# A decoder layer on eight cores: front order q, kv, q, kv, values beside scores in the T units, and eight smaller rearrangements

## The chip, the cores and the metric

One Trainium2 chip, one program on 8 of its cores (two dies of four). The time is the device time of the slowest core in microseconds, the median of three runs. Lower is better.

## What is computed

One step of a hybrid decoder layer in float32, for 1024 prompt tokens of width 1024 and 8 sample tokens (one for each core):

```python
h = rmsnorm(x, g_pre_mix); proj = h @ w_in           # u | q k v o | i f gates | xq | 3 branch gates
y_pool = pool_mix(u, ...)                            # causal means of 2, 4, 8, 16 tokens, minus the token
hm, C, n, m = mlstm_chunkwise(q, k, v, ig, lf, C0, n0, m0)   # 4 heads, exp input gate, sigmoid forget gate
mk, mv = memory_kv(mem, g_mem, w_mem_kv)             # rmsnorm(mem) @ w_mem_kv, 256 memory tokens
y_x = memory_attention(xq, mk, mv)
merged = g0 * (y_pool @ w_br_pool) + g1 * (sigmoid(o) * hm @ w_br_mlstm) + g2 * (y_x @ w_br_xattn)
x = x + rmsnorm(merged @ w_out, g_post_mix)
x = x + rmsnorm(square(relu(rmsnorm(x) @ w_ff1)) @ w_ff2, g_post_mlp)
```

Outputs are x for both groups, the pool buffers, the states C, n and m, and the memory's keys and values.

## The kernel before

**Work of a core.** Each core owns 128 prompt tokens (16 out of each block of 128: `OWN` = 8 blocks of `RUN` = 16) and one sample token, padded to `N` = 130 columns. Activations lie transposed, features on partitions. All cores read the same weights. They come from memory as slabs of 128 x 1024 floats (512 KB) into a ring of nine buffers `slab_raw` (`RING`). A full tile (`full_tile`, L617) multiplies the eight 128 x 128 blocks of a slab by 130 columns in plain float32, two matmul instructions for each block.

**Units.** `unit_order` (L47) writes out by hand the order of the work: `no` (sum of squares of the own tokens), `q`, `kv` (the memory's keys and values), `nm` and `nh` (norms of memory and halo tokens), `xq`, `g` (gates), `xs`, `xt`, `xo` (softmax of the memory attention), `u`, `yp` (pooling), `k` (keys folded into queries), `X` (scores of all tokens against the own queries), `tr`, `ac`, `bc` (transposes and broadcasts of the gate rows), `T` (context of scores and tokens, and the state), `o`, `p`, `x`, `v`, `m` (branches), `out`, `vb` (broadcast of the sample's values for its state), `zs` (norm after `out`), `C` (the final state), `f1`, `f2`, `fs`. TensorE, ScalarE, VectorE and GpSimd each loop over these units in this order. Each unit has one of four PSUM slots (`SLOTS`, two banks each); TensorE waits for the slot of four units earlier to be freed, by a count in `s_free`. SP issues the slabs in order, each when the slab nine earlier has been used.

**Split products.** Slabs of the kinds `kv`, `X` and `T` (`SPLIT`) are split: ScalarE writes the rounded high part (`slab_hi`, L893), VectorE the rest over the raw slab (`slab_lo`, L1109), a few slabs ahead (`AHEAD`, `LOW_AHEAD`). The moving side is split as well (`mem_hl`, `score_hi` and `score_lo`, `wv_hl`); the products high x high, high x low and low x high are added in PSUM (`three_products`, L607 and L608, or three matmuls, L795 to L797).

**Front.** SP loads `vec` (gains), `x_own`, the slabs 0 and 1, `mem`, then slab 4 ahead of 2, 3 and 5 to 8, and the halo tokens `x_halo` (L416 to L425). ScalarE squares `x_own` for `no`, and then writes the eight `mem_hl`; VectorE writes the low parts, and later `hn` (the normed own tokens, L1475). GpSimd adds the squares of `mem` and `x_halo` (`add_squares`, L480 and L482) for `nm` and `nh`.

**Rows.** VectorE scans the gate rows (5 x 1024) into `row_b`, `row_a`, `row_m`, `row_w` (L1344 to L1348). Unit `ac` (L775) transposes them in 32 pieces.

**T units.** For each of eight slabs of tokens `T` runs through the eight token blocks s: three matmuls of `WIDTH[s]` = 512 - 64 s columns into bank 0 (own queries of block s and later; four heads x 16), then eight `three_products` with the scaled values `wv_hl` (260 and 130 columns) into bank 1. ScalarE takes `ctx` and one half of the state, VectorE adds the other half. Between the T units stand small ones for the sample token: `ds` (16 tiny matmuls on its cached keys `ck`, L716), `dt`, `db`, `dp`, `do` (16 on its cached values `cv`, L732). `ck` and `cv` are loaded from ScalarE's queue (L1050, L1051) behind the eviction of gate unit 10; `ds`, behind T1, waits for both.

**Tail.** `out_3`, then `vb` (two broadcasts of 512 columns), `zs`, `C` (two full tiles on `state_f`), then `f1`. The norm's chain behind `zs` is: ScalarE's square root, VectorE's reciprocal (L1438), and two multiplications and additions that give `x1_g` (named `x_g` in the rows; L1443, L1444), which `f1` needs. VectorE's part of `C` copies and scales `c_out`, and then adds the eight `state_t` (L1106), which frees the slot of `vb`; `f1_1` has that slot. At the end `w_f` is stored in two halves of four tiles.

## Time and profile before

| | us |
|---|---|
| median of three runs | 452.9 |
| lowest and highest run | 451.66, 464.65 |
| device time of the profiled execution | 451.65 |
| its span on the slowest core (core 2) | 450.1 |
| shortest span of a core (core 6) | 443.6 |
| TensorE busy (core 2) | 425.7, 95% |
| VectorE, ScalarE, GpSimd busy | 187.2, 117.4, 67.2 |
| moved | 102.94 MB, mean 229 GB/s |

The span runs from a core's first to its last instruction; the device time of the same execution is 1.55 us longer. Engines in the rows: PE is TensorE's matmuls, PEld its weight loads, DVE VectorE, ACT ScalarE, POOL GpSimd, SP the queue of the loads. Times are in us from the span's start. Ends of matmuls are modelled, so starts are the better guide.

### The profile page before, as it was taken

To read this page: it belongs to the slowest core of one execution; us is meant where nothing else is said; L and a number is where in the kernel's file an instruction comes from. 1 tells how busy PE (TensorE), PEld (TensorE's weight loads), DVE (VectorE), ACT (ScalarE), POOL (GpSimd) and SP (SyncE) were. 2 spreads that over 40 slices of the span, in tenths; PEclk is the share of its full clock that TensorE was granted. 3 is DMA by queue.
4 is the path that set the end of the run, shared out by engine and by line. 5 is a ranking of instruction groups with operands and counts; after the bars stand their busy time and mean duration, and the time that the engine had idled before them with its cause. 6 is when DMAs were issued, how large, how long until landed. Compare 5 with 4: busy or idle time off the path is not lost.

```text
span 450.1 us, 9333 instructions; the slowest of 8 cores (443.6 to 450.1 us)
## 1 busy us (share of the span) xinstructions
PE 425.7 (95%) x3432; PEld 415.5 (92%) x3432; DVE 187.2 (42%) x381; ACT 117.4 (26%) x231; POOL 67.2 (15%) x67
## 2 busy tenths in 40 slices
PE   4699999989999999999999999999889999999993
PEld 3598999989999989999999999999789999999993
DVE  1686686599953628632207224211722222000003
ACT  2655005475444216672113000004200000000010
POOL 0130762100000040440003000441320000000000
PEclk9799999999999989988999999999989999999998
DMA  7999998762584757992225887889649888898831
GB/s 170 342 302 287 325 288 250 226 156 94 150 258 141 244 158 196 240 312 77 93 95 185 286 277 219 280 292 302 209 159 295 303 281 288 296 300 294 283 147 47
DMA packets 30726, 102.94 MB, mean 229 GB/s; under 512 B 5724, under 2 KB 5852, under 8 KB 30300
## 3 DMA queue, kind: packets, MB, share of 16 engines
q1 hardware_dynamic: 30396, 101.31, 71.2%
q10 hardware_dynamic: 288, 1.05, 0.8%
q8 instruction: 29, 0.48, 0.5%
q14 instruction: 13, 0.11, 0.1%
HBM read 99.51 MB, written 2.83 MB: 227 GB/s over the span
## 4 chain that ended last, share of the span: by engine, by line
PE 81%; DVE 6%; DMA 6%; issue 3%; ACT 2%; SPq 1%; DVEq 0%; POOL 0%; ACTq 0%; POOLq 0%
PE psum L617 38%; PE psum L871 13%; PE psum L607 5%; DMA cv<-cv 3%; PE psum L708 3%; DMA slab_raw<-w_stream 3%; PE psum L754 3%; PE psum L755 3%; PE psum L756 3%; PE psum L608 2%; PE psum L795 2%; PE psum L796 2%; PE psum L797 2%; DVE state_t L1106 1%; PE psum L810 1%
## 5 line engine op out<-in xcount | busy, mean ns | idle before, releaser
L617 PE MATMUL psum<-x_g,slab_raw 128*128 128x130 f32 x576 | 70.0, 285 | 7.7 <-DMA slab_raw<-w_stream 4.5
L617 PEld LDWEIGHTS psum<-x_g,slab_raw 128*128 128x128 f32 x576 | 69.2, 201 | 8.2 <-issue 8.2
L617 PE MATMUL psum<-hn,slab_raw 128*128 128x130 f32 x640 | 74.8, 279 | 0.0
L617 PEld LDWEIGHTS psum<-hn,slab_raw 128*128 128x128 f32 x640 | 74.1, 194 | 0.6 <-issue 0.5
L871 PE MATMUL psum<-f,slab_raw 128*128 128x130 f32 x512 | 57.5, 275 | 0.0
L871 PEld LDWEIGHTS psum<-f,slab_raw 128*128 128x128 f32 x512 | 57.4, 190 | 0.0
L1109 DVE TENSOR_TENSOR slab_lo<-slab_raw,slab_hi 128x1024 fp32r<-128x1024 f32 x24 | 30.2, 1268 | 11.1 <-ACT slab_hi L893 5.8
L893 ACT ACTIVATE slab_hi<-slab_raw 128x1024 fp32r<-128x1024 f32 x24 | 25.2, 1055 | 8.1 <-DMA slab_raw<-w_stream 8.1
L754 PE MATMUL psum<-key_hl,slab_hi 128*128 128x256 f32 (+6 forms) x88 | 27.1, 308 | 0.0
L755 PE MATMUL psum<-key_hl,slab_hi 128*128 128x256 f32 (+6 forms) x88 | 27.1, 308 | 0.0
L756 PE MATMUL psum<-key_hl,slab_lo 128*128 128x256 f32 (+6 forms) x88 | 27.0, 307 | 0.0
L1151 DVE COPY f_t<-psum 128x260 f32<-128x260 f32 x16 | 6.8, 428 | 41.2 <-PE psum L617 41.2
L607 PE MATMUL psum<-mem_hl,slab_hi 128*128 128x512 f32 x64 | 22.9, 399 | 0.0
L795 PE MATMUL psum<-score_hi,slab_hi 128*128 128x512 f32 (+3 forms) x64 | 21.3, 333 | 0.0
L796 PE MATMUL psum<-score_lo,slab_hi 128*128 128x512 f32 (+3 forms) x64 | 21.3, 333 | 0.0
L797 PE MATMUL psum<-score_hi,slab_lo 128*128 128x512 f32 (+3 forms) x64 | 21.2, 331 | 0.0
L1151 DVE COPY w_f<-psum 128x260 f32<-128x260 f32 x3 | 1.3, 429 | 41.1 <-PE psum L871 41.1
L608 PE MATMUL psum<-mem_hl,slab_lo 128*128 128x256 f32 x64 | 18.1, 283 | 0.0
L940 ACT ACTIVATE w_sq<-w_f 128x260 f32<-128x260 f32 x3 | 1.3, 419 | 62.6 <-DVE w_f L1151 62.6
L1372 DVE TENSOR_TENSOR state_f<-psum,half 128x130 f32<-128x130 f32 x8 | 2.4, 294 | 36.0 <-ACT half L988 36.0
L754 PEld LDWEIGHTS psum<-key_hl,slab_hi 128*128 128x128 f32 x88 | 16.6, 189 | 0.3
L755 PEld LDWEIGHTS psum<-key_hl,slab_hi 128*128 128x128 f32 x88 | 16.6, 189 | 0.2
(306 smaller groups left out, 697.1 us busy)
## 6 DMA issues: line engine op xcount, KB each, us to landing
slab_raw<-w_stream SPq DMA_DIRECT2D x176, 512.0 KB, 5.2
mem<-mem SPq DMA_DIRECT2D x2, 512.0 KB, 11.4
o_kv<-kv_t SPq DMA_DIRECT2D x1, 1024.0 KB
state_t<-state_t SPq DMA_DIRECT2D x1, 1024.0 KB, 8.7
slab_raw<-w_own SPq DMA_DIRECT2D x2, 512.0 KB, 4.9
o_C_s<-state_t SPq DMA_DIRECT2D x1, 1024.0 KB
gv_raw<-gv SPq DMA_DIRECT2D x1, 552.0 KB, 18.1
x_own<-x_own SPq DMA_DIRECT2D x2, 260.0 KB, 5.1
```

The source lines that it names most:

```text
L607: pe.matmul(out[:, 0:2 * width], hi(n, c), moving, start=first, stop=False)
L608: return pe.matmul(out[:, 0:width], lo(n, c), moving[:, 0, :], start=False, stop=last)
L617: last = pe.matmul(bank(u, e)[:, 0:width], b["slab_raw"][:, n % RING, P * c:P * c + P], moving(k), start=k == 0, stop=k == blocks - 1)
L754: pe.matmul(out, hi(n, k), key_hi, start=first, stop=False)
L755: pe.matmul(out, hi(n, k), key_lo, start=False, stop=False)
L756: last = pe.matmul(out, lo(n, k), key_hi, start=False, stop=end)
L795: pe.matmul(out, hi(n, s), b["score_hi"][:, cols], start=first, stop=False)
L796: pe.matmul(out, hi(n, s), b["score_lo"][:, cols], start=False, stop=False)
L797: pe.matmul(out, lo(n, s), b["score_hi"][:, cols], start=False, stop=end)
L871: last = pe.matmul(bank(u, e)[:, 0:N], b["slab_raw"][:, m % RING, P * k:P * k + P], b["f"][:, KD * c + k, :], start=c == 0 and k == 0, sto ...
L893: act.activation(b["slab_hi"][:, i % HI_RING, :], b["slab_raw"][:, n % RING, :], ACT.Copy).then_inc(s_hi, 1)
L1109: dve.tensor_tensor(out, full, high.bitcast(F32), ALU.subtract).then_inc(sem_, 1)
```

## The change

- *Front:* the units go `q_0`, `kv_0`, `q_1`, `kv_1`, `nm`. `vec` and slab 0 are issued from ScalarE's queue; SP issues `x_own`, slab 1, `mem`, then the slabs 2 to 8. The first slab of `kv_0` is split in two halves, and TensorE starts behind the first. VectorE writes `hn` before the low parts of `mem`. `add_squares` moves from GpSimd to VectorE (behind `q_1`, and in `kv_1`).
- *Token blocks:* the own tokens lie in descending order of blocks, so that each `WIDTH[s]` begins at column 0; in `key_hl` the values' columns stand ahead of the keys. The pooled copy `edge` becomes two copies.
- *T units:* `wv_hl` goes. The values' high and low parts lie beside the scores in `score_hi` and `score_lo`; a block has one width of 130 + `WIDTH[s]`, cut at 450 columns (bank 1 up to there, bank 0 behind). ScalarE takes `state_f` straight from PSUM. `ds` and `do` go; their tiny matmuls stand in T1 and T6, and T1 begins with the wait for the caches. GpSimd's low parts of the values are waited for at the start of T0.
- *`ac`:* waits for `row_m` and transposes `row_b`, `row_a`, `row_m`, and then `row_w`.
- *Tail:* `vb` stands ahead of `out_0`. `zs` begins with the second half (blocks 0 to 3) of the first tile of `C`. `c_out` is scaled in the copy. `Y_PARTS` parts the last store in 5 and 3 tiles.

```diff
-    units = [("no",), ("q", 0), ("q", 1), ("kv", 0), ("nm",), ("kv", 1), ("kv", 2), ...
+    units = [("no",), ("q", 0), ("kv", 0), ("q", 1), ("kv", 1), ("nm",), ("kv", 2), ...
-    sample = {1: [("ds",)], 2: [("dt",)], 3: [("db",)], 4: [("dp",)], 5: [("do",)]}
+    sample = {2: [("dt",)], 3: [("db",)], 4: [("dp",)]}
-    units += [("out", i) for i in range(4)] + [("vb",), ("zs",), ("C",)]
+    units += [("vb",)] + [("out", i) for i in range(4)] + [("zs",), ("C",)]
+Y_PARTS = (slice(0, 5), slice(5, 8))
+BANK_ONE = N + LATE_BLOCKS * BLOCK_COLS
...
-            sp.dma_start(b["vec"][:, :], d["vecs"]).then_inc(s_vec, 16)
             for e in range(2):
                 sp.dma_start(b["x_own"][:, 4 * e:4 * e + 4, :], ...
-            slab(0)
             slab(1)
             for e in range(2):
                 sp.dma_start(b["mem"][:, 4 * e:4 * e + 4, :], ...
-            for n in (4, 2, 3, 5, 6, 7, 8):
+            for n in (2, 3, 4, 5, 6, 7, 8):
...
+            act.dma_start(b["vec"][:, :], d["vecs"]).then_inc(s_vec, 16)
+            act.dma_start(b["slab_raw"][:, 0, :], d["w_stream"][0]).then_inc(s_slab[0], 16)
...
+            def add_squares(t, ready, sem_):
+                dve.wait_ge(*ready)
+                dve.tensor_tensor(t[:, 0:4, :], t[:, 0:4, :], t[:, 4:8, :], ALU.add).then_inc(sem_, 1)
+                dve.wait_ge(sem_, 1)
+                dve.tensor_tensor(t[:, 0:2, :], t[:, 0:2, :], t[:, 2:4, :], ALU.add).then_inc(sem_, 1)
...
                 elif kind == "ac":
-                    pe.wait_ge(*summed(("tr",)))
-                    for e, row in enumerate(("row_a", "row_w", "row_m", "row_b")):
+                    pe.wait_ge(s_row_m, 1)
+                    for e, row in ((3, "row_b"), (0, "row_a"), (2, "row_m"), (1, "row_w")):
+                        if row == "row_w":
+                            pe.wait_ge(*summed(("tr",)))
...
                 elif kind == "T":
                     pe.wait_ge(*low_ready(n))
+                    if name[1] == 1:
+                        pe.wait_ge(s_cache, 32)
+                    elif name[1] == KD - 2:
+                        pe.wait_ge(*summed(("dp",)))
+                    if name[1] == 0:
+                        pe.wait_ge(s_wv_lo, 2)
                     for s in range(BLOCKS):
...
-                        out = bank(u, 0)[:, BLOCK_COLS * s:COLS]
-                        pe.matmul(out, hi(n, s), b["score_hi"][:, cols], start=first, stop=False)
-                        pe.matmul(out, hi(n, s), b["score_lo"][:, cols], start=False, stop=False)
-                        pe.matmul(out, lo(n, s), b["score_hi"][:, cols], start=False, stop=end)
-                    if name[1] == 0:
-                        pe.wait_ge(s_wv_lo, 1)
-                    for s in range(BLOCKS):
-                        last = three_products(bank(u, 1), n, s, b["wv_hl"][:, s, :, :], N, s == 0, s == BLOCKS - 1)
+                        if s >= 4:
+                            for at in (2 * s - 8, 2 * s - 7):
+                                if name[1] == 1:
+                                    sample_scores(u, at)
+                                elif name[1] == KD - 2:
+                                    sample_values(u, at)
+                        whole_width = N + WIDTH[s]
+                        for e, since, until, end in ((1, 0, min(whole_width, BANK_ONE), s == BLOCKS - 1), (0, BANK_ONE, whole_width, s == 2)):
+                            if since >= until:
+                                continue
+                            out, cols = bank(u, e)[:, 0:until - since], slice(AT[s] + since, AT[s] + until)
+                            pe.matmul(out, hi(n, s), b["score_hi"][:, cols], start=s == 0, stop=False)
+                            pe.matmul(out, hi(n, s), b["score_lo"][:, cols], start=False, stop=False)
+                            last = pe.matmul(out, lo(n, s), b["score_hi"][:, cols], start=False, stop=end)
...
                 elif kind == "C":
-                    pe.wait_ge(s_state_g, 1)
-                    for e in range(2):
-                        full_tile(u, e, n + e, lambda k: b["state_f"][:, k, :]).then_inc(s_pe, 1)
+                    state_tile(u, 0, n, range(KD // 2, KD)).then_inc(s_pe, 1)
+                    state_tile(u, 1, n + 1, range(KD)).then_inc(s_pe, 1)
...
                 elif kind == "zs":
+                    pe.wait_ge(s_state_g, 1)
+                    pe.wait_ge(s_free[(u + 1) % SLOTS], (u + 1) // SLOTS)
+                    state_tile(u + 1, 0, SLAB_FIRST[u + 1], range(KD // 2))
                     pe.wait_ge(s_z_sum, 2)
...
-    tokens = (np.arange(BLOCKS)[:, None] * P + RUN * c + np.arange(RUN)).reshape(-1)
+    tokens = (np.arange(BLOCKS)[::-1, None] * P + RUN * c + np.arange(RUN)).reshape(-1)
```

## Rows read from the trace of the kernel before

**Rows 1.** The page's 40 slices of core 2: granted clock in tenths

```profile
PEclk9799999999999989988999999999989999999998
```

**Rows 2.** Cores: span and mean granted clock

```profile
core 2: 450.1 us, clock 0.974
...
core 6: 443.6 us, clock 0.989
```

**Rows 3.** TensorE's waits on core 2: us in total, times, longest

```profile
PE psum L617 <- DMA slab_raw<-w_stream: 4.5, 1, 4.5
...
PE psum L775 <- DVE row_w L1348: 0.7, 1, 0.7
```

**Rows 4.** Windows of core 2: busy of PE, PEld, DVE, ACT, POOL; clock; DMA

```profile
18.60:20.00 1.40, 1.35 (x6) 1.39 (x7) 1.23 (x2) 1.40 (x3) 0.00 (x0) 0.50 0.96 301
```

**Rows 5.** Timeline of core 2, front: start, us, engine, line, operation

```profile
14.51 3.30 ACT L907 ACTIVATE mem_hl<-mem,vec 128x256 fp32r<-128x256 f32 x8 [3.44 <-DMA mem<-mem]
15.13 3.26 DVE L1106 SCALAR_TENSOR_TENSOR mem_hl<-mem,vec,mem_hl 128x256 fp32r<-128x256 f32 x8 [6.58 <-ACT mem_hl L907]
...
18.64 6.42 PE L617 MATMUL psum<-x_g,slab_raw 128*128 128x130 f32 x32 [4.46 <-DMA slab_raw<-w_stream]
...
20.87 2.35 POOL L480 TENSOR_TENSOR mem_sq<-mem_sq 128x1024 f32<-128x1024 f32 x1 [17.62 <-DVE slab_lo L1109]
20.92 4.56 DVE L1475 TENSOR_TENSOR hn<-x_g,r_own 128x520 f32<-128x520 f32 x2
```

**Rows 6.** Windows of core 0, behind unit `ac`

```profile
160.00:163.00 3.00, 3.00 (x15) 3.00 (x15) 1.87 (x6) 0.44 (x2) 1.38 (x2) 0.50 0.16 60
```

**Rows 7.** Timeline of core 2, TensorE, unit T3

```profile
207.33 0.48 PE L795 MATMUL psum<-score_hi,slab_hi 128*128 128x512 f32 x1
...
208.11 0.36 PE L795 MATMUL psum<-score_hi,slab_hi 128*128 128x448 f32 x1
...
208.71 0.34 PE L795 MATMUL psum<-score_hi,slab_hi 128*128 128x384 f32 x1
...
210.34 0.24 PE L795 MATMUL psum<-score_hi,slab_hi 128*128 128x128 f32 x1
...
210.64 0.24 PE L795 MATMUL psum<-score_hi,slab_hi 128*128 128x64 f32 x1
...
210.95 0.37 PE L607 MATMUL psum<-wv_hl,slab_hi 128*128 128x260 f32 x1
...
212.92 0.39 PE L737 MATMUL psum<-dec_e,ones 1*128 1x12 f32 x2
```

**Rows 8.** Issue of `cv` and first T0 matmul (core 2); landing on cores 2, 6

```profile
182.30 0.57 ACTq L1051 DMA_DIRECT2D cv<-cv x1
...
185.11 0.48 PE L795 MATMUL psum<-score_hi,slab_hi 128*128 128x512 f32 x1
...
DMA to landing us min/median/max: 14.3/14.3/14.3
...
DMA to landing us min/median/max: 12.2/12.2/12.2
```

**Rows 9.** Timeline of core 2, tail, and one window of it

```profile
301.29 13.22 PE L617 MATMUL psum<-merged,slab_raw 128*128 128x130 f32 x116 [0.42 <-POOL merged L588]
...
314.35 1.88 PE L834 MATMUL psum<-v_diag,ones 128*128 128x512 f32 x4
...
316.97 3.74 PE L617 MATMUL psum<-state_f,slab_raw 128*128 128x130 f32 x32
...
321.13 0.70 DVE L1444 TENSOR_TENSOR x_g<-x_g,x_own_g 128x520 f32<-128x520 f32 x1
...
324.24 3.21 DVE L1106 SCALAR_TENSOR_TENSOR state_t<-psum,dec_n,state_t 128x256 f32<-128x256 f32 x8
...
327.82 2.51 PE L617 MATMUL psum<-x_g,slab_raw 128*128 128x130 f32 x10 [2.93 <-DVE state_t L1106]
...
328.00:332.00 4.00, 4.00 (x22) 4.00 (x23) 0.33 (x1) 0.00 (x0) 2.21 (x2) 0.60 0.14 53
```

More of the change, by code:

```diff
@@ L138 @@
 SCORES = sum(WIDTH)
+LATE_BLOCKS = 5
+BANK_ONE = N + LATE_BLOCKS * BLOCK_COLS
+PAIR_STRIDE = 2 * N + COLS + BLOCK_COLS
+SECOND = N + COLS
+AT = [PAIR_STRIDE * s if s < 4 else SECOND + (PAIR_STRIDE - BLOCK_COLS) * (7 - s) for s in range(BLOCKS)]
+WV_PLACE = [s if s < 4 else 11 - s for s in range(BLOCKS)]
+VALUES_AND_SCORES = SECOND + 4 * (PAIR_STRIDE - BLOCK_COLS)
 def split_range(done, u, ahead):
@@ L710, in _ @@
                     last.then_inc(s_pe, 1)
-                elif kind == "ds":
-                    pe.wait_ge(s_cache, 32)
-                    for m in range(2):
-                        for h in range(HEADS):
-                            at = 2 * (HEADS * m + h)
-                            last = pe.matmul(bank(u, 0)[:, at:at + 2], b["ck"][:, h, P * m:P * (m + 1)], b["xq_f"][:, h, DEC:N], start=True, stop=True)
-                    last.then_inc(s_pe, 1)
                 elif kind == "dt":
-                    pe.wait_ge(*summed(("ds",)))
+                    pe.wait_ge(s_dec_s, 1)
                     for m in range(2):
@@ L727, in _ @@
                     last.then_inc(s_pe, 1)
-                elif kind == "do":
-                    pe.wait_ge(*summed(("dp",)))
-                    for h in range(HEADS):
-                        for m in range(2):
-                            last = pe.matmul(bank(u, 0)[:, 2 * h:2 * h + 2], b["cv"][:, m, h * P:(h + 1) * P], b["dec_pt"][:, HEADS * m + h, :],
-                                             start=m == 0, stop=m == 1)
-                    last.then_inc(s_pe, 1)
                 elif kind == "db":
@@ L752, in _ @@
                             out = bank(u, e)[:, 0:until - since]
-                            key_hi, key_lo = (b["key_hl"][:, k, i, c0 + since:c0 + until] for i in range(2))
+                            key_hi, key_lo = (b["key_hl"][:, k, i, since:until] for i in range(2))
                             pe.matmul(out, hi(n, k), key_hi, start=first, stop=False)
```

195 lines of the change are left out of this document (116 added, 79 removed).

## Prediction

> **What bounds the kernel now.** I began with the page's 40 slices and the table of cores. TensorE works in nearly every slice, and its granted clock dips in the second one, near 160 us, near 200 us and near 325 us [rows 1]. The cores differ by 6.5 us: core 2 needs 450.1 us at a mean clock of 0.974, core 6 needs 443.6 us at 0.989 [rows 2]. So the kernel is a stream of matmuls, and what can be gained is idle time of TensorE, matmul time itself, and stretches at the half clock. Next I read TensorE's waits: 4.5 us for a slab in the front, 0.7 us for `row_w` [rows 3], 0.4 us for `merged` and 2.9 us for `state_t` in the tail [rows 9]. The other engines count only where TensorE waits for them. All sums are for core 2 of the profiled execution: span 450.1 us, device time 451.65 us, so 1.55 us lie around the span. The median of the three runs is 452.9 us, 1.25 us above it.
>
> What the half clock costs: 32 matmuls of 130 columns take 3.74 us at the full clock [rows 9] and 6.42 us in `q_1`, behind the wait in the front, where the clock stands at 0.50 [rows 4, 5]. One such stretch costs 2.7 us.
>
> **Front.** Before, `q_0` is followed by a wait of 4.5 us for slab 2, until 18.64 [rows 3, 5]. Afterwards `kv_0` is second, and needs `mem`, both halves of its split, and a slab. ScalarE's eight `mem_hl` start at 14.51 and last 3.30 us, VectorE's eight end at 18.39 [rows 5]. They run back to back at 0.41 us each, so the landing of `mem` sets their start, not the engines. `vec` and slab 0 leave SP's queue, where `mem` stands behind them, which lets `mem` be issued up to 1 us sooner; but the same bytes are still ahead of it. Behind the last `mem_hl` (17.8 or up to 1 us earlier) comes half a split of 512 columns on ScalarE, at most 0.8 us (two of the 0.41), and half a subtraction on VectorE, 0.7 us (520 columns take 0.70 [rows 9]). `kv_0` then starts at 18.3 to 19.3, where `q_1` started at 18.64. The work behind is the same, in another order. I take 0, with ends -1 and +1. The half clock stays, as the gap stays. The four sums of `add_squares` go to VectorE: on GpSimd the first took 2.35 us [rows 5]; on VectorE, at 0.70 us for 520 columns, they are 1.4 + 0.7 + 0.7 + 0.35 = 3.2 us. Ahead of it VectorE gains: the two `hn` took 4.56 us beside GpSimd's sum [rows 5] against 0.70 us for one operation of the same size in the tail [rows 9]. Behind `add_squares` on VectorE stand the low halves for `kv_2`; TensorE has `kv_1` in front of it as cover. If that cover is gone, the cost is one of these operations, 1 us.
>
> **The row transposes.** `ac` waits 0.7 us for `row_w` [rows 3]. Afterwards it starts with `row_b`, `row_a` and `row_m`, which are ready one operation earlier; `row_w` is ready before the last eight transposes. Gain 0.7. Whether the half clock behind it (0.50 over 160 to 163 us on core 0 [rows 6]) goes as well is open. The idle time shrinks, 32 transposes and 16 tiny matmuls stay. I take no gain; the other end is 2.7. The Trainium skill (TensorE: Matmul & The Clock Gate, Part 4: PE-mode transpose) says that transposes don't count as busy time for the clock; by that rule the stretch stays low and the gain is 0.7 alone, as I take it, and if it failed here the sum would be up to 2.7 us lower.
>
> **The eight T units, matmul time.** Now each token block costs three matmuls of its score width, then eight pairs on T's values. From the starts [rows 7]: 448 columns 0.60 us for three, 384 to 192 columns 1.63 us together, 128 columns 0.30, 64 columns 0.31, the values 1.97; the first block (512) 0.78. Sum 5.59 us. Afterwards the values are 130 columns ahead of the scores: widths 642, 578, 514, 450, 386, 322, 258, 194, cut at 450. Four pieces of 450 cost 4 x 0.60, the rests of 192, 128 and 64 cost 0.3 each (a matmul no longer gets cheaper there, as 128 and 64 columns cost the same), 386 to 194 cost 1.63. With 0.18 for the start and the join to the next unit that is 2.40 + 0.91 + 1.63 + 0.18 = 5.12. Columns are the same, matmuls are 33 for 40. Gain 0.47 a unit, 3.7 us over eight. The ends are 2.5 and 4.5. The 16 tiny matmuls of `ds` and of `do` move into T1 and T6; each still loads its weights, so I take 0 for them. ScalarE has one copy more for each unit and VectorE none: hidden under 5 us of matmuls.
>
> **The wait that is added.** T1 now begins with a wait for `ck` and `cv`, which so far only `ds`, behind T1, needed. ScalarE still issues them behind gate unit 10. On core 2 `cv` is issued at 182.30 and lands 14.3 us later, at 196.6; on core 6 it takes 12.2 [rows 8]. T0 starts at 185.11 [rows 8], 2.8 us behind the issue, and T1 is due 5.1 us later, 7.9 us behind the issue. So TensorE stands still for 14.3 - 7.9 = 6.4 us on core 2 and 4.3 us on core 6. Behind it in the queue is everything that TensorE still has to do, and nothing can pass it. On core 2 some 0.9 us of waits ahead of `ds` go, so 5.5 net; and core 2 had a dip of the clock there already [rows 1], which I count as unchanged. On the other cores the still stretch is as long as the one in the front, which ends at the half clock, so they pay 4.3 + 2.7 = 7.0 us.
>
> **The tail.** Before, from the end of `m_3` (299.4, which is 301.29 less the wait of 0.42 and twelve matmuls of `out_0`) to the start of `f1_1` (327.82) pass 28.4 us: 0.4 waiting for `merged`, 1.7 for `vb`, then `zs`, 3.74 for `C`, `f1_0`, and 2.93 waiting until VectorE's eight operations on `state_t` free `vb`'s slot [rows 9]. Afterwards `vb` fills the wait for `merged` and is folded in long before; `out_0` to `out_3` (14.4 us without their wait, from 299.4 to `vb` at 314.35) end at 315.5. A quarter of `C` (0.94 us) covers the wait for the last squares, `zs` ends near 317.3, and the chain of the norm is late next: `x1_g` was ready at 321.83 [rows 9], now at 322.2. The rest of `C`, 2.8 us, ends at 320.1, so 0.7 us are idle before `f1_0` and 0.6 us inside it. `f1_1` starts at 325.0. Gain 2.8 us. The clock was 0.60 over 328 to 332 us [rows 9], a loss of 0.4 x 4 = 1.6 us behind the idle time; with the idle time cut from 3.2 to 1.3 us I count it as gained. Sum 4.4, ends 2.5 and 5. The other parting of the last store (5 and 3 tiles) moves 65 KB out of the last transfer: 0.1 at most, taken as 0.
>
> **The sum.** Core 2: 450.1 - 0.7 - 3.7 + 5.5 - 4.4 = 446.8. Core 6: 443.6 - 0.7 - 3.7 + 7.0 - 4.4 = 441.8. Cores that were slow before because of dips at other places come out between. The slowest is the one whose `cv` lands last. With 1.55 us around the span that is 448.3 us for core 2's landing, 447.5 for the next. I say 448.0 us, 1% less than before; a difference of 2% is about what a measurement of this kernel can tell from no change.
>
> **Rivals.**
> 1. *The wait in T1 doesn't show:* `ck` and `cv` land within 8 us of their issue, because fewer slabs compete. Against it: 12.2 and 14.3 us [rows 8]. The time is then 448.0 - 4.3 - 2.7 = 441.0.
> 2. *The dips go:* the front's gap, and the one near 160 us, fall below what lowers the clock on all cores. For it: core 6, with the same program, has a mean clock of 0.989 against 0.974 [rows 2], so not every core has every dip. With one dip less on the slowest core 445.3.
> 3. *The front loses:* slab 0 on ScalarE's queue shares the engines with `x_own`, so `q_0` starts late, and VectorE's added sums are late for `nm` or for the softmax. For it: DMA is full from 14 us on. Price 2 to 3 us, so 450.5. The Trainium skill (DMA: Bandwidth & Descriptors, Queues, rings and completion order) says that an engine takes turns between the queues it has work for; by that, `x_own` would land behind twice its bytes. No row here has two queues at work that early.
> 4. *The other side:* the wait in T1 is longer. The gains are 8.8 us, the wait with its half clock costs 7.0 where `cv` takes 12.2 us; on the slowest core the change loses as soon as `cv` lands later than 12.2 + 1.8 = 14.0 us after issue on a core that had no dip there. Core 2's 14.3 is past it. At 16 us the time is 453.5.
>
> **Chances.** Forecast 0.45, rival 1 0.17, rival 2 0.18, rival 3 0.12, rival 4 0.08. Faster by over 2% (below 443.8) is rival 1 and some of rival 2: 0.23. Slower by over 2% (above 462) needs more than one of them: 0.03. Within 2%: 0.74. The range is 440.5 to 453.5; the forecast's own is 445.5 to 450.
>
> **What would show it.** Right: a wait of TensorE for `cv` of 3 to 6 us ahead of T1 on every core and half clock behind it; T units with starts 5.1 us apart at full clock; no wait for `row_w`, `merged` or `state_t`; `kv_0` starting at 18 to 19 us behind a gap. Wrong: no wait for `cv`, T units of 5.5 us, a wait of over 1 us for VectorE in the front, or idle time over 2 us ahead of `f1_1`.

## The result, and the profile after

The changed kernel takes 450.3 us (median of 10 runs, 449.61 to 467.95); before took 452.54 us beside it. The ratio is 0.9962, with a 95% interval of 0.9948 to 0.9977: 0.4% faster, where 1% was forecast. In some executions the cores of one die or of both show a granted clock of about 0.92 and take some 3% longer or more, whatever the kernel (three of the ten here, four of the ten of before); ratios leave such executions out. The profiled execution takes 450.02 us, and its slowest core is now core 3.

The table of the cores, and the page's slices of core 3:

```profile
core: us from the first to the last instruction, mean granted TensorE clock
...
core 2: 447.9 us, clock 0.983
core 3: 448.2 us, clock 0.988
core 4: 442.7 us, clock 0.988
...
core 6: 448.1 us, clock 0.984
```

```profile
PE   3799899999999999959999999999999999999993
...
PEclk9999999999999999979999999999999999999998
```

Against [rows 1] the dip of the clock in the second slice, the one near 160 us and the one near 325 us are not there on this core. One dip is left, and with it a slice in which TensorE is busy only half of the time: slices of 11.2 us put it at 190 to 202 us. The fastest core gained 0.9 us and core 6 lost 4.5 [rows 2], so the cores have to be read one by one. TensorE's waits on core 3 (engine, line, waited for: us in total, times, longest):

```profile
PE psum L666 <- ACT sq_own L989: 7.3, 2, 6.1
PE psum L827 <- DMA cv<-cv: 5.6, 1, 5.6
PE psum L617 <- DVE slab_lo L1151: 4.9, 2, 2.9
PE psum L627 <- DVE x_g L1507: 1.0, 2, 0.7
PE psum L707 <- DVE probs L1337: 1.0, 1, 1.0
PE psum L700 <- DVE xq_f L1206: 0.9, 1, 0.9
...
PE psum L793 <- DVE row_w L1410: 0.7, 1, 0.7
```

The wait for `cv` was forecast. The one for `row_w` should be gone and is not [rows 3]. Of the two for the low part of a slab, the one of 2.9 us is the gap ahead of `kv_0`, which stands in the place of the 4.5 us before `q_1` [rows 3]; the other, 2.0 us inside `kv_3`, is new. So are the wait for `xq_f`, and `probs` at 1.0 us (0.4 before, on core 2): VectorE has become late for TensorE in the front. Two cores, 4 and 7, have no second wait for a low part.

The same core by stretches (window, its length, TensorE's busy time, granted clock, DMA share, GB/s):

```profile
19.00:22.00 3.00, 2.49 (x14) 1.00 0.99 337
43.00:46.00 3.00, 1.27 (x8) 1.00 1.00 205
...
160.00:163.00 3.00, 2.35 (x38) 1.00 0.93 345
195.00:200.00 5.00, 3.06 (x10) 0.54 0.98 336
200.00:205.00 5.00, 5.00 (x30) 0.78 0.42 148
206.00:211.00 5.00, 5.00 (x34) 1.00 0.32 105
325.00:330.00 5.00, 5.00 (x45) 1.00 0.69 209
```

Behind the gap in the front the clock is 1.00, where it was 0.50 [rows 4]; behind the wait for `cv` it is 0.54, then 0.78. Timeline of TensorE on core 3 (start, us, line, operation; in brackets the idle time ahead):

```profile
11.26 5.32 PE L627 MATMUL psum<-x_g,slab_raw 128*128 128x130 f32 x32
...
25.20 3.74 PE L627 MATMUL psum<-x_g,slab_raw 128*128 128x130 f32 x32
...
160.75 0.63 PE L793 MATMUL psum<-ident,row_b 5*128 5x5 f32 x8 [0.66 <-DVE row_w L1410]
...
196.94 0.71 PE L827 MATMUL psum<-score_hi,slab_hi 128*128 128x450 f32 x1 [5.55 <-DMA cv<-cv]
...
323.50 1.13 PE L627 MATMUL psum<-x_g,slab_raw 128*128 128x130 f32 x8 [0.74 <-DVE x_g L1507]
324.91 7.29 PE L627 MATMUL psum<-x_g,slab_raw 128*128 128x130 f32 x63 [0.28 <-DVE x_g L1507]
```

`q_1` at 25.20 takes 3.74 us instead of 6.42 [rows 5], so the half clock there is gone, but `q_0`, the same 32 matmuls, now takes 5.32 us. `f1` waits 1.0 us in all, where it waited 2.9 us for `state_t` [rows 9] and 0.3 us for `x_g` before.

Where the time went, by the start of the first matmul of a stage (of T0 the second, 0.3 us behind the first), as the mean of all eight cores:

| | before | after | difference |
|---|---|---|---|
| start to the first key unit | 86.6 | 89.3 | +2.6 |
| first key unit to T0 | 98.1 | 97.4 | -0.7 |
| T0 to the unit behind T7 (`den`) | 49.2 | 51.3 | +2.1 |
| `den` to `f2` | 146.3 | 141.8 | -4.5 |
| `f2` to the end | 66.4 | 66.4 | 0 |

The sum is -0.5 us, as the mean of the spans says (446.6 to 446.1). The tail gave what was forecast, and the front lost 2.6 us where 0 was forecast. The T units with their wait cost 2.1 us, where the forecast's terms give 3.3 on every core but core 2.

### The profile page after: what moved, and what is told of

Read it like the earlier page. It is cut to its first block, busy times and chain, and to the rows that moved or that the text cites. A ratio compares the mean times of both kernels' runs of the same rounds, so it can differ in the third digit from the quotient of the medians.

```text
span 448.2 us, 9217 instructions; the slowest of 8 cores (442.7 to 448.2 us)
## 1 busy us (share of the span) xinstructions
PE 418.6 (93%) x3376; PEld 407.5 (91%) x3376; DVE 187.8 (42%) x377; ACT 118.2 (26%) x241; POOL 63.2 (14%) x72
## 4 chain that ended last, share of the span: by engine, by line
PE 73%; DVE 10%; DMA 7%; ACT 3%; issue 3%; SPq 2%; POOL 1%; DVEq 0%; ACTq 0%; POOLq 0%
PE psum L627 34%; PE psum L903 13%; PE psum L827 3%; DMA cv<-cv 3%; PE psum L738 3%; PE psum L769 3%; PE psum L770 3%; PE psum L829 3%; PE psum L828 3%; PE psum L771 3%; DMA slab_raw<-w_stream 3%; SPq L447 2%; DMA x_own<-x_own 2%; DVE pool_mean L1213 2%; DVE pool L1215 2%
## 5 line engine op out<-in xcount | busy, mean ns | idle before, releaser
L627 PE MATMUL psum<-x_g,slab_raw 128*128 128x130 f32 x576 | 67.0, 279 | 1.0 <-DVE x_g L1507 1.0
L627 PEld LDWEIGHTS psum<-x_g,slab_raw 128*128 128x128 f32 x576 | 66.5, 194 | 1.4 <-issue 1.4
L1151 DVE TENSOR_TENSOR slab_lo<-slab_raw,slab_hi 128x1024 fp32r<-128x1024 f32 (+1 forms) x25 | 29.3, 1184 | 16.2 <-ACT slab_hi L929 11.3
L827 PE MATMUL psum<-score_hi,slab_hi 128*128 128x450 f32 (+7 forms) x88 | 30.2, 343 | 5.6 <-DMA cv<-cv 5.6
L828 PE MATMUL psum<-score_lo,slab_hi 128*128 128x450 f32 (+7 forms) x88 | 29.0, 329 | 0.0
L829 PE MATMUL psum<-score_hi,slab_lo 128*128 128x450 f32 (+7 forms) x88 | 28.9, 330 | 0.0
L827 PEld LDWEIGHTS psum<-score_hi,slab_hi 128*128 128x128 f32 x88 | 17.6, 200 | 6.3 <-issue 5.7
L617 PEld LDWEIGHTS psum<-mem_hl,slab_hi 128*128 128x128 f32 x64 | 12.0, 188 | 8.0 <-issue 5.4
L828 PEld LDWEIGHTS psum<-score_lo,slab_hi 128*128 128x128 f32 x88 | 17.6, 200 | 0.6
L829 PEld LDWEIGHTS psum<-score_hi,slab_lo 128*128 128x128 f32 x88 | 17.5, 199 | 0.6
```

The source lines that it names most:

```text
L617: pe.matmul(out[:, 0:2 * width], hi(n, c), moving, start=first, stop=False)
L627: last = pe.matmul(bank(u, e)[:, 0:width], b["slab_raw"][:, n % RING, P * c:P * c + P], moving(k), start=k == 0, stop=k == blocks - 1)
L827: pe.matmul(out, hi(n, s), b["score_hi"][:, cols], start=s == 0, stop=False)
L828: pe.matmul(out, hi(n, s), b["score_lo"][:, cols], start=False, stop=False)
L829: last = pe.matmul(out, lo(n, s), b["score_hi"][:, cols], start=False, stop=end)
L1151: dve.tensor_tensor(out, full, high.bitcast(F32), ALU.subtract).then_inc(sem_, 1)
```

## The experiments

Theory A at the outset: the wait of T1 costs some 5 us, and the rest of the change is worth that much. Theory B: the front holds the missing gain. Each kernel is given by its ratio to before, measured beside it, since the median of before differed by batch (453.1, 451.7 and 451.6 us, and 473.1 and 468.1 us in two at a low clock).

**Front back, all of it.** Order `q_0, q_1, kv_0`, loads on SP, squares on GpSimd, `hn` behind `q_0`:

```diff
-    units = [("no",), ("q", 0), ("kv", 0), ("q", 1), ("kv", 1), ("nm",), ("kv", 2), ...
+    units = [("no",), ("q", 0), ("q", 1), ("kv", 0), ("nm",), ("kv", 1), ("kv", 2), ...
```

> The changed kernel with the whole front as before (order q_0, q_1, kv_0, nm, kv_1; vec and slab 0 on SP's queue, slab 4 ahead of 2; whole splits; hn behind q_0; add_squares on GpSimd); T units, ac and tail stay changed. Theory A (the front lost 2 to 4 us because VectorE and ScalarE come late for the second slab of kv_3 and for the softmax): the softmax transposes start 1 to 3 us sooner against the changed kernel's slowest cores, no wait for slab_lo before kv_3's second tile, the waits for xq_f and probs fall from 0.9 and 1.0 to 0 and 0.4; time 447.5, ratio to before 0.989. Theory B (the front costs nothing and the shortfall lies in the wait for cv and the clock): time stays at 450, ratio 0.996.

Measured: 451.25 us, ratio 0.9959 (0.9928 to 0.9990), the same as the changed kernel. By stages it isn't the same: the first key unit starts at 87.7 us (mean of the cores) for 89.3, and T0 to `den` takes 53.6 us for 51.3, since `cv` now lands 12.0 to 15.0 us after its issue for 11.1 to 13.7. The front's loss was there, and the wait for `cv` took the gain back.

**The sample's scores later.** The wait for the caches and the sixteen tiny matmuls go to T2:

```diff
-    sample = {2: [("dt",)], 3: [("db",)], 4: [("dp",)]}
+    sample = {3: [("dt",)], 4: [("dp",)], 5: [("db",)]}
...
-                    if name[1] == 1:
+                    if name[1] == 2:
                         pe.wait_ge(s_cache, 32)
```

> The changed kernel with the sample's scores, and the wait for ck and cv, in T2 instead of T1 (dt behind T3, dp behind T4, db behind T5). Theory A (the wait in T1 costs 3.4 to 5.6 us and a half clock behind it 2 to 2.7 us): the wait falls to under 0.7 us, no half clock in T1, the stretch from T0 to den falls from 51 to 53.6 us to 45 to 46; time 443.5, ratio 0.981. Theory B (the loads are limited by bandwidth, and cv lands a T unit later when TensorE keeps consuming slabs): a wait of 3 us or more moves to T2, time 447 or more.

Measured: 445.32 us, ratio 0.9823 (0.9766 to 0.9879). T0 to `den` falls from 51.3 to 45.9 us. Five cores show no wait for `cv`, three wait 0.5, 0.8 and 1.1 us. Theory A holds: the wait was worth 5 us, though the time is 1.8 us above its 443.5. The first key unit stays late, at 89.7 us.

**Squares back on GpSimd**, alone, in the changed order (`add_squares` issued by GpSimd, as before).

> The changed kernel with only add_squares back on GpSimd. Theory A1 (the sums on VectorE, 3.2 us, are what makes it late): the 2.0 us wait for slab_lo in kv_3 and the waits of 0.9 and 1.0 us for xq_f and probs go; time 447.5, ratio 0.989. Theory A2 (VectorE is late because nm now stands behind kv_1: ScalarE writes the nine hnm first and the square root at 41.7 us, and the reciprocal of 1.75 us and two scalings stand ahead of the last split): the 2.0 us wait and both others stay, time 449.5 to 451.

Measured: 454.74 us, ratio 1.0022 (0.9984 to 1.0060). So in the changed order the sums cost more on GpSimd. Of the 4.2 us by which the profiled spans grew in the mean (450.3 for 446.1) only 0.8 stand ahead of the first key unit; 1.4 are stretches at a lower clock up to T0, and 1.9 a longer wait for `cv`, and whether the sums bring these about isn't shown. Timeline of VectorE on core 3 of this kernel, and of GpSimd:

```profile
29.68 4.81 DVE L1160 TENSOR_TENSOR slab_lo<-slab_raw,slab_hi 128x1024 fp32r<-128x1024 f32 x2 [2.15 <-ACT slab_hi L938]
```

```profile
28.78 2.40 POOL L495 TENSOR_TENSOR mem_sq<-mem_sq 128x1024 f32<-128x1024 f32 x1 [24.27 <-ACT mem_sq L1088]
31.32 2.08 POOL L497 TENSOR_TENSOR mem_sq<-mem_sq 128x512 f32<-128x512 f32 x1
```

Two low parts take 4.81 us beside GpSimd's sums; in the changed kernel two of them take 2.36. The waits for `xq_f` (on most cores) and `probs` stay, and the time is longer, so theory A1 is refuted.

**Norm of `mem` behind that of the halo.** VectorE's reciprocal for `mem_r` and the scaling of the first tiles of `kv` are put behind `nh`.

```diff
                 elif kind == "nm":
-                    step(dve.reciprocal(b["mem_r"][:, :], b["mem_std"][:, :]))
-                    scale_kv(0)
-                    scale_kv(1)
...
+                    step(dve.reciprocal(b["mem_r"][:, :], b["mem_std"][:, :]))
+                    for e in range(3):
+                        scale_kv(e)
```

> The changed kernel with VectorE's part of nm (mem_r and the scalings of kv_t 0 to 2) moved behind its part of nh; add_squares stays on VectorE. Theory A2 (nm's part ahead of the last split): the wait for slab_lo in kv_3 goes (2.0 us) and hnm is ready 2 to 3 us sooner, so the waits for xq_f and probs shrink by 1 us or more; time 447.5, ratio 0.989. Theory A1 (the sums are the cause): no change, 450.

Measured: 453.1 us, ratio 0.9990 (0.9961 to 1.0020). The second wait for a low part is gone, and `q_2` starts at 47.8 us for 48.6 (means). But `xs` still starts at 72.2 us (72.1), and TensorE waits 1.3 us for `xq_f` in a place where it did not; `cv` took 14.6 us and cost 6.6. So a wait of TensorE in the front can go without gain: something between 48 and 72 us is bound to VectorE and not to TensorE's start. What stands there is a chain: norm of the halo, windows on GpSimd, and four pooling groups on VectorE, with the evictions of `q` and `xq` and the softmax between them, back to back. The section on the prediction shows how long it is, and why this edit gained nothing.

**The slot of `tr`.** `ac` has the PSUM slot of `tr`, which is four units earlier. The slot was freed by the instruction that writes `row_w`, so the wait for the slot stood ahead of the new wait for `row_m`. Here `row_a`'s instruction, the last one to read the slot, frees it:

```diff
-                    step(dve.tensor_tensor(b["row_a"][:, :], rows_a, b["row_b"][:, :], ALU.subtract))
+                    dve.tensor_tensor(b["row_a"][:, :], rows_a, b["row_b"][:, :], ALU.subtract).then_inc(free, 1)
...
-... b["row_m"][:, T - 1:T], None, ALU.subtract).then_inc(free, 1)
+... b["row_m"][:, T - 1:T], None, ALU.subtract).then_inc(s_row_w, 1)
```

> This is the changed kernel with the sample scores and their wait in T2 (as in the run that moved them, 445.3 us) plus one edit: the slot of tr is freed by the instruction that writes row_a, and row_w signals a semaphore of its own, so that ac can start with row_b before row_w is written. Theory A (the missing 0.7 us of ac is the wait for tr's slot): TensorE's wait for row_w is gone, 0.7 us less on every core, 444.6; where a core had a stretch of half clock near 160 us it keeps it, since the tiny matmuls stay. Theory B (the chain of the rows as a whole is late, row_m too): a wait of 0.5 us or more stays ahead of ac, 445.3. Theory C (the gap is what lets the clock fall at 160 to 166 us): the stretch of half clock goes on all cores as well, 2 us and more, 442.5.

Measured: 443.6 us, ratio 0.9825 (0.9789 to 0.9861); that of the kernel without it has too wide an interval to tell 0.7 us. The trace tells it: from `tr` to the last eight transposes of `ac` (`row_w`) 10.1 us pass on every core (10.8 before the edit). Timeline of TensorE on core 2, and windows of core 0 and of core 3:

```profile
160.27 0.55 PE L687 MATMUL psum<-gate_w,hnd 128*2 128x10 f32 x16
160.75 0.65 PE L794 MATMUL psum<-ident,row_b 5*128 5x5 f32 x8
```

```profile
core 0: us, PE busy (x), PEclk, DMA share, GB/s
...
160.50:163.50 3.00, 3.00 (x28) 0.83 0.78 223
163.50:167.00 3.50, 3.50 (x20) 0.66 0.49 149
```

```profile
core 3: us, PE busy (x), PEclk, DMA share, GB/s
...
160.50:163.50 3.00, 3.00 (x38) 1.00 0.79 227
163.50:167.00 3.50, 3.50 (x24) 1.00 0.57 185
```

TensorE is busy without a gap on both cores, and on core 0 the clock falls all the same. From there to `bc` 5.8 us or so pass on six cores and 4.2 to 4.3 on two, so a dip costs 1.6 us, and it needs no wait: what stands ahead of it is the stretch of transposes and tiny matmuls. Theory A holds, and theory C is refuted. The Trainium skill (TensorE: Matmul & The Clock Gate, Part 4: PE-mode transpose) says that a transpose doesn't count as TensorE being busy in the way that a matmul does. The six cores agree with it; the two on which the clock stays at 1.00 behind the same instructions do not, so why a core dips or not stays open.

**Front back, with the wait for `cv` out of the way.**

> This is the changed kernel with the sample scores in T2 plus the whole front as before (order q_0, q_1, kv_0; loads on SP; squares on GpSimd; hn behind q_0). With the wait for cv out of the way the front shows by itself. From the mean start of the first key unit over the cores (before 86.5, changed 89.2, changed with the old front 87.7 us) theory A (the new front loses, and the shorter wait for cv hid it) expects 1.5 us less than 445.3: 443.8. Theory B (front neutral) expects 445.3 within 0.5. Theory C (the clock gain of the new front counts on the slowest core) expects 446.5.

Measured: 442.67 us, ratio 0.9799 (0.9768 to 0.9830). The first key unit starts at 87.4 us for 89.7, `f2` at 372.3 for 374.9, and the mean of the spans is 439.0 for 441.4. The front is a loss of 2.3 us: theory A, which expected 1.5, had the sign, and the loss is larger.

**The fourth pooling group behind the maxima of `xs`.**

```diff
+                    pooled(3)
...
-                if name in POOL_AFTER:
+                if name in POOL_AFTER and POOL_AFTER[name] < 3:
                     pooled(POOL_AFTER[name])
```

> This is the kernel of e6 with one edit more: VectorE's fourth pooling group (four instructions, 3.0 us) stands behind the maxima of xs, in the 3.4 us in which VectorE waits for ScalarE's exponentials, instead of ahead of them. Theory A (what the front loses comes from VectorE, whose work from the halo's norm to the softmax has no idle time): the softmax starts some 0.8 us sooner, TensorE's wait for probs (1.0 us) falls below 0.3, the wait for xq_f (0.9 us) stays, and the time is 0.8 us below e6. Theory B (TensorE's stream or GpSimd's windows are the bound): the waits only move, e6 within 0.3 us.

Measured: 443.53 us, ratio 0.9821 (0.9788 to 0.9854), the same as without this edit. The wait for `probs` stayed at 0.96 us. VectorE and GpSimd on core 0:

```profile
78.43 0.18 DVE L1338 RECIPROCAL soft<-soft 128x4 f32<-128x4 f32 x1 [0.58 <-ACT probs L1042]
78.71 3.07 DVE L1339 TENSOR_TENSOR probs<-probs,soft 128x1024 f32<-128x1024 f32 x1
```

```profile
78.37 2.33 POOL L489 TENSOR_TENSOR gv_hl<-gv_g,gv_hl 128x1104 fp32r<-128x1104 f32 x1
```

The reciprocal came 1.2 us sooner after the maxima than in the changed kernel, but the multiplication behind it took 3.07 us, where it takes 1.23 without GpSimd. It began 0.34 us after GpSimd's operation; 78.37 + 2.33 is 80.70, and from there to its end, 81.78, are 1.08 us, about its own length. So it seems to have stood still until GpSimd was done. Counted from the first write of `xq_f`, the multiplication started 1.9 us sooner than in the changed kernel (12.8 us for 14.7, means) and was ready at the same time. The Trainium skill (SBUF — State Buffer, Who interferes with whom) says the same of a VectorE instruction with two inputs in SBUF against a GpSimd instruction that reads SBUF, and the trace agrees: 3.07 for 1.23 us.

**`vb` back behind `out_3`**, all else of the tail as changed:

```diff
-    units += [("vb",)] + [("out", i) for i in range(4)] + [("zs",), ("C",)]
+    units += [("out", i) for i in range(4)] + [("vb",), ("zs",), ("C",)]
```

> This is the changed kernel with the sample scores in T2, and vb back behind out_3. All else of the tail's part stays. Theory A (the gain in the tail is vb's place): f1_1 again takes the slot that VectorE's eight operations on state_t free, and these operations stand ahead of the norm's chain as well; TensorE waits 3 to 5 us ahead of or inside f1, with half clock behind it on some cores: 4 to 6 us more than 445.3, 450. Theory B (the gain is the scaling of c_out and the split of C's first tile): under 1.5 us more, 446.5 at most.

Measured: 447.86 us, ratio 0.9919 (0.9889 to 0.9949), 4.3 us above the kernel with the row's slot freed, of which 0.7 is that edit's. By stages `den` to `f2` takes 143.9 us in the mean, for 141.7 with the scores in T2 alone: 2.2 us of the tail's 4.5 (1.6 us on five cores, 3.3 on three). The rest of the difference stands ahead of the tail (the slowest core waited 2.7 us for the halo's squares in the front). VectorE and TensorE on core 4:

```profile
315.95 3.23 DVE L1148 SCALAR_TENSOR_TENSOR state_t<-psum,dec_n,state_t 128x256 f32<-128x256 f32 x8 [1.00 <-PE psum L863]
319.09 0.95 DVE L1501 RECIPROCAL z_row<-z_row 128x130 f32<-128x130 f32 x1
```

```profile
300.83 13.21 PE L627 MATMUL psum<-merged,slab_raw 128*128 128x130 f32 x116 [0.42 <-POOL merged L598]
...
321.94 1.13 PE L627 MATMUL psum<-x_g,slab_raw 128*128 128x130 f32 x8 [1.70 <-DVE x_g L1507]
```

The eight operations now delay the norm's chain, and TensorE waits 1.7 us for it. So half of the tail's gain is the place of `vb`. The other half is left for the rest (`c_out` scaled in its copy, a part of `C` ahead of the norm), which was not taken apart. Neither theory had this split.

**The softmax freed, and the parts of the front.** The next kernel joins what had been found, and two more take the front apart. It has the scores in T2, `tr`'s slot, old front, fourth pooling group late, and one more edit, that GpSimd's `gv_hl` waits for `probs`:

```diff
                 if name == ("g", 1):
                     pool.wait_ge(s_gv_hi, 1)
+                    pool.wait_ge(s_probs, 1)
```

> This kernel joins what the runs so far point to: the changed kernel with the sample scores in T2, the slot of tr freed at row_a, the front as before, VectorE's fourth pooling group behind the maxima of xs, and one edit more: GpSimd's low parts of gv_hl (2.33 us) wait until probs is written. In the run without this edit the softmax started 1.2 us sooner, but VectorE's multiplication to probs took 3.07 us beside GpSimd's operation instead of 1.23, and TensorE's wait for probs stayed at 0.96. Theory A (the two engines' overlap is what holds up probs): the multiplication takes 1.23 us, the wait for probs is gone, and the time is 0.7 (ac) and 1.0 (probs) below the run with the old front, which had a ratio of 0.980 to before: 0.976. Theory B (the wait just moves to a later place, such as the keys, which need gv_hl): no more than 0.7 below, 0.9785.

> As e9_best, but with one part of the changed front kept: the four sums of squares on VectorE instead of GpSimd. In the changed order the sums on GpSimd cost 0.6% more. Theory A (the gain belongs to the operation, since hn no longer takes 4.56 us beside GpSimd's sum): here too it is up to 0.5% faster than e9_best, 1 to 2 us. Theory B (in the old order VectorE has idle time behind hn, and the sums were hidden): the same within 0.5 us.

> The changed kernel with the sample scores in T2 and only the two loads back: vec and slab 0 issued by SP ahead of x_own and slab 1, in the old order of one queue; the new order of the units, the halved first slab and the squares on VectorE stay. It parts the queue from the order. Theory A (the second queue delays x_own and q_0 by 1 us, and what follows keeps that): q_0 starts at 9.3 to 10.5 us instead of 10.4 to 12.8, its wait of two pieces is one, and the time is 1 us less than with the sample scores moved alone (ratio 0.9823): 0.980. Theory B (kv_0 waits for mem and its split in any case, so the early start of q_0 only lengthens that gap): kv_0 still starts at 18 to 20 us, ratio 0.982, and the half clock behind the gap comes back on most cores, 1 to 2 us more.

In this batch every core, of before too, ran at a granted clock of about 0.91 to 0.94. The times are 464.07, 464.61 and 465.71 us, with before at 473.12, and they tell little of the sizes at the full clock; the third has a ratio of 0.9826 (0.9772 to 0.9880), that of the kernel with the scores in T2. In the first the multiplication to `probs` took 1.23 us, and the waits for `probs`, `xq_f` and `row_w` were gone. With the loads alone back, `q_0` started at 9.9 us instead of 11.5, and `kv_0` at 18.5 instead of 19.0. They were measured again, with a fourth:

> The kernel that joins the best parts once more (sample scores in T2, the slot of tr freed at row_a, old front, fourth pooling group behind the maxima of xs, GpSimd's gv_hl behind probs), since the job before ran at a granted clock of 0.92 to 0.94 on all cores and tells no effect of the front's clock. Its profile there had no wait for row_w, xq_f or probs. Theory A: the gains add up at the full clock too: 0.7 and 1.0 us below the old front alone (ratio 0.980), so 0.976. Theory B: the stream ahead of the key units is bound elsewhere, 0.9785 or more.

> As e13_best with the four sums of squares on VectorE, as in the changed kernel. Theory A (sums on VectorE are a gain in themselves): 1 to 2 us faster than e13_best. Theory B (in the old order both places are hidden): the same within 0.5 us.

> The changed kernel with the sample scores in T2 and the two first loads back on SP's queue. At the low clock q_0 started at 9.85 us (mean of the cores; 11.5 with the second queue), but kv_0 only 0.5 us sooner (18.5 for 19.0). Theory A (the second queue costs): ratio 0.980. Theory B (the longer gap ahead of kv_0 brings the half clock back): 0.984 to 0.986.

> The changed kernel with the sample scores in T2 and only the order back: q_1 ahead of kv_0, hn behind q_0; the second queue and the sums on VectorE stay. With the kernels that have the whole front back (ratio 0.980), the loads alone back, and none of it back (0.9823) it parts the front in three. Theory A (the order of the units is what costs, since the new one makes VectorE write low parts, norms and scaled kv tiles in a row while TensorE waits): 0.980 as with the whole front back. Theory B (the second queue is what costs): 0.982.

In this batch cores of before and, in the profiled executions, of the first three kernels (two, four and all eight of them) again had a clock of 0.92, so there is no ratio (461.02, 459.55 and 460.87 us; before 468.07). Cores that kept their clock had spans of 434.4 to 438.0 us (first, six cores) and 434.2 to 436.8 us (squares on VectorE, four cores): no difference for the squares in the old order, as theory B said. With the order alone back all cores kept their clock in four of five executions: 442.79 us, spans of 438.6 us in the mean for 441.4 with the scores in T2 alone, first key unit at 87.0 us for 89.7. With the whole front back it had been 87.4. Of the loads alone four unprofiled executions have 14 cores that kept their clock. Their spans are 440.7 us in the mean, 5.9 below such cores of before in the same batch; with the scores in T2 alone it is 6.3 below, with the whole front back 7.9, with the order alone back 8.3. So the order of the units is what costs, as theory A said, and the second queue shows no cost. VectorE on core 3 of the changed kernel (first fence), on core 0 with the order back (second) and on core 2 of before (third):

```profile
41.78 1.75 DVE L1313 RECIPROCAL mem_r<-mem_std 128x256 f32<-128x256 f32 x1 [1.19 <-ACT mem_std L981]
43.71 1.29 DVE L1277 TENSOR_TENSOR kv_t<-kv_t,mem_r 128x512 f32<-128x512 f32 x2 [0.17 <-DVE mem_r L1313]
44.92 1.22 DVE L1151 TENSOR_TENSOR slab_lo<-slab_raw,slab_hi 128x1024 fp32r<-128x1024 f32 x1
...
47.45 0.95 DVE L1319 RECIPROCAL halo_r<-halo_std 128x128 f32<-128x128 f32 x1
```

```profile
29.34 1.74 DVE L1307 RECIPROCAL mem_r<-mem_std 128x256 f32<-128x256 f32 x1
...
43.91 0.95 DVE L1312 RECIPROCAL halo_r<-halo_std 128x128 f32<-128x128 f32 x1
45.03 1.23 DVE L1315 TENSOR_TENSOR hnm<-hnm,halo_r 128x1024 f32<-128x1024 f32 x1 [0.17 <-DVE halo_r L1312]
```

```profile
44.98 0.95 DVE L1254 RECIPROCAL halo_r<-halo_std 128x128 f32<-128x128 f32 x1
```

With `nm` behind `kv_1` the reciprocal and two scalings fall ahead of the low part that TensorE needs next (the wait of 2.0 us) and ahead of the halo's reciprocal `halo_r`, and with `nm` behind `kv_0` they are done twelve microseconds sooner.

Last, the joined kernel once with the order alone back and once with the whole front back:

> The changed kernel with the sample scores in T2, the order of the front back (q_1 ahead of kv_0), the slot of tr freed at row_a, the fourth pooling group behind the maxima of xs and GpSimd's gv_hl behind probs; the second queue and the sums on VectorE stay. With the order alone back the first key unit started at 87.0 us (mean of the cores) for 89.7. Theory A (the edits add up): 0.7 for ac and 1.0 to 1.9 for the softmax (probs and xq_f) below the kernel with the order alone back; some 440.5 us where before takes 452.5, ratio 0.973 to 0.975. Theory B (something else sets the pace up to the key units): 0.978.

> The same with the whole front back (one queue, sums on GpSimd): on cores that kept the full clock its spans were 434.4 to 438.0 us in the last job, 2 to 3 us under those of the order alone back without the other edits. Theory A: ratio 0.973 to 0.976, the same as e17_all within 1 us, since queue and sums made no difference that shows. Theory B (one of the two parts counts once the softmax no longer waits): a difference of over 1.5 us.

Measured: 439.49 us, ratio 0.9733 (0.9710 to 0.9756), and 440.78 us, ratio 0.9764 (0.9741 to 0.9788). The edits add up, and the first beats both kernels: 2.7% below before, and by the ratios 2.3% below the changed kernel. Theory A holds for the first; the second just misses its 0.976 and its 1 us between them. In the profiled executions each has one core on which something was added (a wait of 2.7 us for `cv` on core 7 of the first; a stretch at a lower clock between the key units and `tr`, 1.6 us, on core 7 of the second), and the means of their spans are 436.8 and 437.1 us. TensorE's waits on core 7 of the first:

```profile
PE psum L829 <- DMA cv<-cv: 2.7, 1, 2.7
...
PE psum L702 <- DVE xq_f L1208: 0.5, 1, 0.5
```

There `cv` took 15.9 us to land, so even T2 can be too early.

## Why the prediction was off

The forecast was 448.0 us and rival 3 ("the front loses", 2 to 3 us, 450.5) had a chance of 0.12. The result, 450.3 us, is rival 3's number and lies in the range, but of the causes that this rival named only one, VectorE late, was found, and not for the reason given (its added sums); other errors of the sum cancel. So the number is in part luck. Step by step:

- **Front: the step that failed.** "The work behind is the same, in another order. I take 0" was +2.6 us. Where `kv_0` starts was right (17.4 to 19.5 us over the cores; 18.3 to 19.3 forecast). What was wrong is the view that only TensorE's order counts there. The prediction's own sign of this, a wait of over 1 us for VectorE in the front, was there: 2.0 us inside `kv_3`. Up to the first key unit the pace is set by VectorE's chain that begins with the halo's reciprocal `halo_r`. Starts in us, means of the eight cores:

| | `halo_std` (ScalarE) | `halo_r` (VectorE) | first `xq_f` (VectorE) | first key unit |
|---|---|---|---|---|
| before | 42.4 | 44.1 | 64.1 | 86.6 |
| changed | 42.4 | 46.6 | 66.6 | 89.3 |
| changed, squares back on GpSimd | 43.0 | 47.4 | 67.4 | 90.1 |
| changed, norm of `mem` behind that of the halo | 43.2 | 44.6 | 66.7 | 89.4 |
| scores in T2 | 42.5 | 47.0 | 67.0 | 89.7 |
| scores in T2, order back | 42.0 | 44.3 | 64.3 | 87.0 |
| scores in T2, whole front back | 43.0 | 44.8 | 64.8 | 87.4 |

`halo_std` comes as early as before, but VectorE takes it up 2.4 us later, as its part of `nm` now stands just ahead. From `halo_r` to the first key unit 42.7 us pass in these kernels (42.5 in before), on every core within 0.2 us. In the kernel with the norm of `mem` behind that of the halo they are 44.9: the same operations were only moved from ahead of `halo_r` to behind it, which is why it gained nothing. Of the causes that the rival named the second queue plays no part that shows: `q_0` starts 0.9 us later (10.8 for 9.9 us, means; `x_own`'s second half landed 7.0 us after its issue on core 3, for 5.8 on core 2 before), but that is idle time ahead of `kv_0` in any case. The sums, looked at alone, gain on VectorE: 3.0 us in all there, for 3.2 forecast, while the two `hn` fell from 4.56 to 1.31 us. VectorE late for low parts and for the softmax is the one that counts, and the order makes it so.
- **"The half clock stays, as the gap stays"** was wrong on core 3 and three others (0, 2 and 6), where `kv_0` takes 5.7 us; on the other four it takes 7.2. Nor was the 2.7 us of core 2 the price elsewhere: before, `q_1` took 6.42 us on core 2 and 5.2 to 5.6 on the other cores. It now takes 3.74 on all, while `q_0` went from 4.4 to 4.9 us in the mean (the last section shows its rate). All this could not help, as VectorE's chain set the pace: TensorE's idle time from 5 to 85 us rose from 5.8 to 7.8 us in the mean.
- **`ac`, 0.7 us: no gain.** I looked at the instructions that write the rows and not at the slot that the unit waits for. On cores without a dip the way from the first key unit to T0 is 96.2 us before and after. The -0.7 of the table is fewer dips of 1.6 us: nine on the eight cores before, six after. With the slot freed the 0.7 us came. That the dip stays was right.
- **T units: the new period was right, the gain too large.** At the full clock a period of 5.14 us was measured (206.37 to 211.51), for 5.12. But the unit before took 5.47 us (T7, every core) and not 5.59, a sum read off one unit with a slow first block. The gain is 0.33 us a unit; from T0 to `den`, without wait and dip, it is 2.7 us (48.5 to 45.8) for the 3.7 of the sum, inside the stated ends.
- **The added wait: right in kind.** 3.0 to 5.6 us on the cores, with a stretch at a lower clock behind it on all but core 5. That stretch cost 1.6 us on six cores and 2.5 on core 3, not 2.7. On core 6 T0 to `den` grew by 3.4 us, for the 3.3 that the terms give: here luck helped, as a T gain 1.0 us too large met a clock cost 1.1 us too large. On core 2 it grew by 0.5, for 1.8: its `cv` landed after 13.2 us, not 14.3.
- **Tail: right in size**, 4.5 us for 4.4 on every core, and in its parts: idle time from 3.65 to 1.0 us and no half clock. What hid in it is that half is owed to the place of `vb`, and that the other half was not taken apart.
- **Slowest core.** The sum for core 2 was 446.8 us, and its span is 447.9: the front +0.4, then up to T0 +1.4 (a dip more) for -0.7, the T units +0.5 for +1.8, the tail -4.6 for -4.4. The slowest is core 3, 448.2, up from 444.0: the front +3.4, the T units +5.6, the tail -4.6. Which core is the slowest differs by execution.
- **The upper end of the range** does not follow from its terms: with `cv` 1.7 us later than core 2's 14.3, and the half clock, 448.3 becomes 452.7 and not 453.5.

## What to carry to other kernels

A new order for the matmul engine is a new order for every engine that loops over the same list: write down, for each helper engine, what stands ahead of the item that the matmuls need next, and what the last chain before a synchronising step (here halo's norm, windows, pooling, softmax) starts behind (here 42.7 us hang on `halo_r`). A wait that is moved earlier in a unit does nothing while the unit's buffer is freed by a later instruction: read every wait ahead of the first matmul. And a load that is waited for must be due later than its slowest landing on any core; moving one wait by one unit gave more (1.4%) than the change as a whole (0.4%).

## What the runs showed of the hardware

- A VectorE multiplication of 128x1024 took 3.07 us instead of 1.23, and ended about its own length behind GpSimd's operation of 2.33 us. With GpSimd's operation put behind it, it took 1.23 us again. The overlap took back a gain of 1.9 us on the way to the softmax.
- Dips of the clock near 160 us come in steps of 1.6 us and on other cores in each kernel's trace, also where no idle time of TensorE is ahead of them (slot of `tr` freed, core 0), only transposes and tiny matmuls.
- The landing of one 512 KB load (`cv`) varied from 11.1 to 15.9 us between cores and kernels at the full clock; in one kernel at a clock of 0.93 a core had 8.8 us. Where the first key unit came 1.6 us sooner (whole front back), T0 to `den` grew by 2.3 us, as `cv` landed later.
- In the first microseconds the granted clock in the windows doesn't show the rate. On core 3 of the changed kernel a window of 1 us inside `q_0` holds 7 matmuls, and one 3 us later 12, at a clock column of 1.00 in both:

```profile
12.00:13.00 1.00, 1.00 (x7) 1.00 0.91 291
...
15.00:16.00 1.00, 1.00 (x12) 1.00 1.02 418
```

On core 2 of before `no` ran in one piece and `q_0` at the full rate (3.75 us); on core 3 of the changed kernel `no` has a gap of 1.24 us in its middle, and `q_0` begins at the lower rate. The gap alone doesn't explain it: on core 5 of before `no` ran in one piece too, and `q_0` took 5.00 us.
